# Modulation products in four column groups with a selector matmul, and the first norm's scale and shift kept as columns

## The chip, the cores and the metric

The kernel runs on one core of a Trainium2 chip. TensorE (PE) multiplies, VectorE (DVE) and ScalarE (ACT) work on tiles, GpSimd (POOL) and SyncE (SP) mostly start DMA transfers. The metric is the device time of one execution in microseconds, the median of several; lower is better.

## The reference

A two-layer backbone over 256 latent tokens (`x`) and 256 context tokens (`xc`), width D = 1024. What matters here is how each layer begins:

```python
for l in range(DEPTH):
    mx = jnp.split((s_lat @ w_mod[l] + b_mod[l])[:, None, :], 6, axis=-1)
    mc = jnp.split((s_ctx @ w_mod[l] + b_mod[l])[:, None, :], 6, axis=-1)
    hx = rmsnorm(x, g_mix[l]) * (1 + mx[1]) + mx[0]
    hc = rmsnorm(xc, g_mix[l]) * (1 + mc[1]) + mc[0]
    px = jnp.split(hx @ w_in[l], split_at, axis=-1)
    ...
    x = x + mx[2] * y_x
    h2x = rmsnorm(x, g_ffn[l]) * (1 + mx[4]) + mx[3]
    x = x + mx[5] * moe(...)
```

`s_lat` and `s_ctx` are one row each, so the modulation is a product of 2 x 1024 with 1024 x 6144 per layer: parts 0 to 5 of 1024 columns each. After `w_in` come a gated linear attention with four heads in two directions (GLA), a neighbourhood attention with six heads (NA), a depthwise convolution of 31 taps, `w_out`, the second norm, a router and an expert layer (MoE).

## The kernel before

Everything is float32, on one core. Each engine has its own instruction stream, written out in the order in which the engine runs it; semaphores join them. PE writes into four PSUM banks that are handed out in turn (`take`; a bank is waited for until its last reader is done), and four that are fixed.

**Modulation.** A unit is one 1024 x 256 piece of `w_mod` (1 MB), so a part has four units and there are 48 units in all. `mod_unit` (L1661) does a unit as eight products, one for each 128 rows of the weight, with the two columns `scol` as stationary operand; all add up in 2 rows x 256 columns of one bank. DVE adds them to bias rows (L1201) and after four units finishes the row (L1207 for the scale parts); POOL writes it to HBM (`modd`, L682) and loads it back, broadcast over all 128 partitions, into `rows`. The weight pieces come through a ring of three slots (`dring`, SP, L524); a slot is loaded again once its products are done.

**Start.** The eight units of layer 0's parts 1 and 0 come first on PE. Then the first norm: per tile of 128 tokens ACT sums squares (L439), DVE scales by the reciprocal root and the broadcast scale row (L1111), adds the shift row (L1115), PE transposes (L1675), ACT and DVE take the result out as a high part `hTh` and a remainder `hTl` (L452, L1124). SP loads the first piece of `w_in` only after the last broadcast rows have landed. Each weight piece is split in the same way (`sub_hi` L878 on ACT, `sub_lo` L1225 on DVE) before PE uses it (L1709, L1703). In layer 1 the norm is preceded by the gathers and sums of layer 0's experts.

**NA and GLA.** The other 24 units of layer 0 (its parts 2 to 5 and layer 1's 0 and 1) and 16 of layer 1 are spread over the NA steps, 24 in layer 0 and 12 in layer 1. In step n PE does the scores of step n+1 (L1746, L1747), the transposes of n (L1761), the step's modulation units, and the output product of n (L1768). DVE does the maximum of n+1 (L1309), a convolution tap (L1336), the copy of the transposes (L1318), the unit's L1201, the other taps, the output's scaling (L1325). ACT does the exponential of n+1 (L929).

Between the steps lie four GLA groups. A group begins on DVE with differences (L1368, ending with L1371); ACT takes eight exponentials of them (L942 to L952); DVE multiplies the first by k (L1374, "kint"), for which PE's transposes (L1782) wait; the rest follows. `na_between` puts steps at three places of each group: in layer 0 one in the first place (between the differences and kint), one in the second and two in the third; in layer 1 one, none and one. The first step of each group, which is the one that stands between the differences and kint, is called the **boundary step** here. What is left of the steps (8 in layer 0, 4 in layer 1) is the **tail**, where pieces of the convolution's and the GLA's norms are put between steps.

## Time and profile before

| | us |
|---|---|
| median of 3 runs | 2293.53 (2291.43 to 2293.77) |
| profiled execution, its span | 2290.7 |
| PE busy in the span | 2012.9 (88%) |
| DVE busy | 1615.7 (71%) |
| ACT busy | 1163.2 (51%) |

The profiled execution is given by its span alone, from its first to its last instruction; what a timed run has around it is not in it. A busy PE is one that has an instruction in flight, not one at its peak. Of the span, about 80 us lie before the first `w_in` product, 142 us are layer 0's projections, some 230 us its NA and GLA, and the MoE takes the largest part of each layer.

### The profile page before, as it was taken

The numbers are of one execution on the slowest core, as the hardware profiler recorded it, in microseconds if no ns is written. First come the engines' busy times: TensorE is split into PE (matmuls) and PEld (weight loads), VectorE is DVE, ScalarE is ACT, GpSimd is POOL, SyncE is SP. The second block draws the span as 40 slices with busy tenths as digits, with TensorE's granted clock in tenths as the row PEclk, the third lists the DMA queues.
The fourth block names the chain that finished last, engine by engine and source line by source line (L and its number), as shares of the span: only waits on it lengthen the run. The fifth ranks groups of instructions, "written<-read, shape, count | busy, mean of one in ns | idle before, by whom it ended". The sixth has DMA issues, their size and how long they took to land.

```text
span 2290.7 us, 28746 instructions
## 1 busy us (share of the span) xinstructions
PE 2012.9 (88%) x9444; PEld 1485.6 (65%) x9456; DVE 1615.7 (71%) x2021; ACT 1163.2 (51%) x1395; POOL 206.5 (9%) x286
## 2 busy tenths in 40 slices
PE   6799998993999999999995599889289999999993
PEld 2578454443777777777774487444277777777772
DVE  0444666534799999999995555663479999999994
ACT  0232211211677777777774243111167777777773
POOL 3300000002000000000001230000100000000000
PEclk9899888995999999999998799779689999999996
DMA  7741323561448999999984493228479999999963
GB/s 249 230 168 56 111 93 108 197 247 33 161 158 308 370 374 381 368 383 368 377 320 166 135 291 111 94 82 298 134 263 362 380 371 377 379 367 381 379 252 117
DMA packets 203587, 572.45 MB, mean 250 GB/s; under 512 B 16490, under 2 KB 82124, under 8 KB 203524
## 3 DMA queue, kind: packets, MB, share of 16 engines
q1 hardware_dynamic: 177108, 487.82, 57.7%
q0 software_dynamic: 21232, 64.92, 8.3%
q10 hardware_dynamic: 5184, 18.88, 2.0%
q8 instruction: 38, 0.62, 0.1%
q14 instruction: 25, 0.20, 0.0%
HBM read 527.79 MB, written 43.78 MB: 250 GB/s over the span
## 4 chain that ended last, share of the span: by engine, by line
PE 75%; DVE 12%; issue 5%; DMA 4%; ACT 3%; POOL 1%; DVEq 0%; POOLq 0%; ACTq 0%; SPq 0%
PE ps L1938 43%; PE ps L1661 7%; PE ps L1709 7%; PE ps L1703 4%; PE ps L1867 4%; DVE slab_lo L1589 2%; PE ps L1747 2%; ACT slab_hi L1015 1%; DMA dring<-in_w_mod 1%; DVE xT_lo L1598 1%; PE ps L1926 1%; PE ps L1802 1%; DVE xT_hi L1595 1%; DVE arena L1604 1%; DVE arena L1336 1%
## 5 line engine op out<-in xcount | busy, mean ns | idle before, releaser
L1589 DVE TENSOR_TENSOR slab_lo<-arena,slab_hi 128x1024 fp32r<-128x1024 f32 x816 | 969.9, 1221 | 102.2 <-ACT slab_hi L1015 96.3
L1015 ACT CAST slab_hi<-arena 128x1024 fp32r<-128x1024 f32 x816 | 847.7, 1052 | 357.8 <-PE ps L1938 322.8
L1938 PE MATMUL ps<-slab_hi,xT_hi 128*128 128x512 f32 x1088 | 349.6, 403 | 5.1 <-DVE xT_lo L1598 5.1
L1938 PE MATMUL ps<-slab_lo,xT_hi 128*128 128x512 f32 x1088 | 345.9, 399 | 0.0
L1938 PE MATMUL ps<-slab_hi,xT_lo 128*128 128x512 f32 x1088 | 344.7, 398 | 0.0
L1938 PEld LDWEIGHTS ps<-slab_lo,xT_hi 128*128 128x128 f32 x1088 | 207.1, 190 | 50.8
L1938 PEld LDWEIGHTS ps<-slab_hi,xT_lo 128*128 128x128 f32 x1088 | 206.6, 190 | 50.5
L1938 PEld LDWEIGHTS ps<-slab_hi,xT_hi 128*128 128x128 f32 x1088 | 204.4, 190 | 53.3 <-DVE xT_lo L1598 6.0
L1661 PE MATMUL ps<-dring,scol 128*2 128x256 f32 x768 | 200.3, 422 | 11.6 <-DMA dring<-in_w_mod 11.6
L1938 PE MATMUL ps<-slab_hi,hbT_hi 128*128 128x512 f32 x544 | 179.6, 412 | 27.6 <-DVE slab_lo L1589 19.9
L1938 PE MATMUL ps<-slab_hi,hbT_lo 128*128 128x512 f32 x544 | 173.0, 399 | 0.0
L1938 PE MATMUL ps<-slab_lo,hbT_hi 128*128 128x512 f32 x544 | 172.5, 398 | 0.0
L1225 DVE TENSOR_TENSOR sub_lo<-dring,sub_hi 128x768 fp32r<-128x768 f32 (+2 forms) x54 | 55.8, 1037 | 149.7 <-ACT sub_hi L878 149.7
L1661 PEld LDWEIGHTS ps<-dring,scol 128*2 128x2 f32 x768 | 67.5, 92 | 133.9 <-issue 59.4
L1938 PEld LDWEIGHTS ps<-slab_hi,hbT_hi 128*128 128x128 f32 x544 | 98.6, 191 | 61.2 <-DVE slab_lo L1589 33.7
L878 ACT CAST sub_hi<-dring 128x768 fp32r<-128x768 f32 (+2 forms) x54 | 48.2, 896 | 172.2 <-PE ps L1709 124.0
L808 POOL COPY idx<-idx 128x1 int32 x34 | 38.4, 1130 | 1052.1 <-PE ps L1920 1047.5
L1938 PEld LDWEIGHTS ps<-slab_lo,hbT_hi 128*128 128x128 f32 x544 | 103.3, 190 | 25.5
L1938 PEld LDWEIGHTS ps<-slab_hi,hbT_lo 128*128 128x128 f32 x544 | 103.5, 190 | 24.9
L929 ACT ACTIVATE arena<-ps,stat 128x512 f32<-128x512 f32 (+1 forms) x36 | 22.0, 612 | 183.4 <-DVE stat L1309 183.4
L1201 DVE TENSOR_TENSOR rows<-ps,rows 2x256 f32<-2x256 f32 x48 | 19.7, 412 | 133.2 <-PE ps L1661 132.7
L1709 PE MATMUL ps<-hT_hi,sub_hi 128*128 128x512 f32 (+2 forms) x240 | 92.6, 386 | 6.5 <-DVE sub_lo L1225 6.5
(254 smaller groups left out, 2341.5 us busy)
## 6 DMA issues: line engine op xcount, KB each, us to landing
arena<-in_w_gate SPq DMA_DIRECT2D x128, 1024.0 KB, 7.3
arena<-in_w_up SPq DMA_DIRECT2D x128, 1024.0 KB, 7.6
arena<-in_w_down SPq DMA_DIRECT2D x128, 1024.0 KB, 7.1
dring<-in_w_mod SPq DMA_DIRECT2D x48, 1024.0 KB, 5.2
dring<-in_w_in SPq DMA_DIRECT2D x12, 1536.0 KB, 12.1
yd<-arena ACTq DMA_DIRECT2D x34, 512.0 KB, 7.4
rows<-modd POOLq DMA_DIRECT2D x20, 512.0 KB, 6.6
yd<-zeros POOLq DMA_DIRECT2D x1, 10240.0 KB, 39.7
```

Of the source, the lines that this page charges most:

```text
L808: pool.tensor_copy(idx[:, 0:1], idx[:, bass.ds(i + 1, 1)]).then_inc(sem(f"m{l}_col"), 1)
L878: did(act.copy(hi, src), "sub_hi", l, n)
L1015: act.copy(split_of(n)[0], mring[:, u, half * D:(half + 1) * D]).then_inc(s["hi"], 1)
L1225: did(dve.tensor_tensor(lo, src, hi.bitcast(F32), ALU.subtract), "sub_lo", l, n)
L1336: did(dve.scalar_tensor_tensor(ca4[:, ct, 0:n, :], cp4[:, ct, 0:n, j:j + SEQ], ccol[:, ct, j:j + 1], ca4[:, ct, 0:n, :], ALU.mult, ALU.add ...
L1589: dve.tensor_tensor(lo, mring[:, u, half * D:(half + 1) * D], hi.bitcast(F32), ALU.subtract).then_inc(s["lo"], 1)
L1661: mm = pe.matmul(b[0:2, 0:MW], scol[:, kk, :], w[:, kk * MW:(kk + 1) * MW], start=kk == 0, stop=kk == KD - 1)
L1703: mm = pe.matmul(psum[t][:, 0:UW], h[:, kk, t * P:(t + 1) * P], w[:, k2, :], start=(kk, j) == (0, 0), stop=(kk, j) == (KD - 1, 2))
L1709: mm = pe.matmul(b[0:wd, 0:width], w[:, kk, :], h[:, kk, 0:width], start=(kk, j) == (0, 0), stop=(kk, j) == (KD - 1, 2))
L1747: mm = pe.matmul(b[:, 0:T - k0], nq3[r, h // 2, t * P:(t + 1) * P], nk3[r, h // 2, k0:T], start=not lat, stop=True, skip_group_check=True)
L1867: mm = pe.matmul(b[:, :], hT3[:, kk, t * P:(t + 1) * P], slabs(("out", l, kk // 3))[:, (kk % 3) * D + c * 512:(kk % 3) * D + (c + 1) * 512 ...
L1938: mm = pe.matmul(psum[base + c][:, :], x[:, at], w[:, c * 512:(c + 1) * 512], start=first and kk == 0, stop=last and kk == KD - 1)
```

## The change

Of the modulation:

- The stationary operand becomes 128 x 32 (`scol` with 30 columns of zeros), and product kk writes to the 32 PSUM rows of column group kk % 4. One product more, of 48 rows with a one-hot column, adds the bias (the whole of `b_mod` lies in 48 partitions of `crow`, with 1 added for the scale parts).
- ACT copies the 128 x 256 partial sums to SBUF (`mod_partial`), and PE adds the four groups with a 0/1 matrix `sum2` (`mod_sum`), in a bank of its own: as two rows for parts 2 to 5, as columns for parts 0 and 1.
- Parts 0 and 1 stay as columns in `mcol` and go to HBM no more; DVE's L1201 and L1207 become copies and small products.

Of the first norm: DVE only scales by the reciprocal root, PE transposes, both engines copy to `xnT`, and then, in 16 chunks of 128 x 256, ACT makes `hTh` as scale x + shift, and DVE computes the same and subtracts. At the start only two units come before the norm; the other six stand behind its transposes. SP no longer waits for broadcast rows before `w_in`.

```diff
-        scol = sb("scol", [P, KD, 2])
+        scol = sb("scol", [P, KD, 32])
...
+        def before_partial(ml, part, u):
+            n = mod_seq().index((ml, part, u))
+            return mod_seq()[n - 2] if n >= 2 else None
...
-                sp.wait_ge(*(past(f"comb{NT - 1}", l - 1) if l else past("rows_mix1", 0)))
+                if l:
+                    sp.wait_ge(*past(f"comb{NT - 1}", l - 1))
...
# ACT
+            def mod_partial(ml, part, u):
+                if before := before_partial(ml, part, u):
+                    act.wait_ge(*past("w_full", "msum", *before))
+                did(act.copy(partial(ml, part, u), full("mod", ml, part, u)[:, 0:MW]), "w_act", "mod", ml, part, u)
...
+                for kk in range(KD):
+                    for s_ in range(NT // NX):
+                        if (kk, s_) == (0, 0):
+                            act.wait_ge(*past("mcol", l))
+                            for t in range(NT):
+                                for c in range(2):
+                                    act.wait_ge(*emptied("ht", l, "mix", t, c))
+                        sl = slice(s_ * SEQ, (s_ + 1) * SEQ)
+                        did(act.activation(hTh[:, kk, sl], xnT3[:, kk, sl], ACT.Identity, scale=mcol[:, l, 0, kk, s_:s_ + 1],
+                                           bias=mcol[:, l, 1, kk, s_:s_ + 1]), "ht_hi", l, kk, s_)
...
                         if n + 1 < len(lst):
                             na_exp(n + 1)
+                        for ml, (part, u) in share(mod_units(l), n, len(lst)):
+                            mod_partial(ml, part, u)
# DVE
+                    if which == "mix":
+                        did(dve.tensor_scalar(buf, xres[:, t, :], stat[:, 28 + t:29 + t], None, ALU.mult), "h1", l, t)
+                        return
...
+                        did(dve.tensor_scalar(xnT3[:, kk, sl], xnT3[:, kk, sl], mcol[:, l, 0, kk, s_:s_ + 1],
+                                              mcol[:, l, 1, kk, s_:s_ + 1], ALU.mult, ALU.add))
+                        own()
+                        did(dve.tensor_tensor(hTl[:, kk, sl], xnT3[:, kk, sl], hTh[:, kk, sl].bitcast(F32), ALU.subtract),
+                            "ht_lo", l, kk, s_)
# PE, mod_unit
+                pe.matmul(b[0:32, 0:MW], ident[64:64 + DEPTH * 6 * MU, r:r + 1].to_broadcast([DEPTH * 6 * MU, 32]), brow,
+                          start=True, stop=False)
                 for kk in range(KD):
-                    mm = pe.matmul(b[0:2, 0:MW], scol[:, kk, :], w[:, kk * MW:(kk + 1) * MW], start=kk == 0, stop=kk == KD - 1)
+                    g = kk % 4
+                    mm = pe.matmul(b[32 * g:32 * g + 32, 0:MW], scol[:, kk, :], w[:, kk * MW:(kk + 1) * MW],
+                                   start=kk in (1, 2, 3), stop=kk >= 4)
                 full(mm, "mod", ml, part, u)
...
+            def mod_sum(ml, part, u):
+                b = take(pe, "msum", ml, part, u)
+                pe.wait_ge(*emptied("mod", ml, part, u))
+                x = partial(ml, part, u)
+                if as_columns(part):
+                    for i in range(2):
+                        mm = pe.matmul(b[:, 2 * i:2 * i + 2], x[:, i * P:(i + 1) * P], cst("sum2"), start=True, stop=True)
+                else:
+                    mm = pe.matmul(b[0:2, 0:MW], cst("sum2"), x, start=True, stop=True)
+                full(mm, "msum", ml, part, u)
...
                         for ml, (part, u) in share(mod_units(l), n, len(lst)):
                             mod_unit(ml, part, u)
+                            mod_sum(ml, part, u)
```

Two places show how instructions now stand. First ACT at the second GLA group of layer 0, before: the last step's exponential, the group's eight exponentials with a small one for the state factors (L942 to L952), the boundary step's exponential of the next step (L929), the copy for which the group's products wait (L954), and three more steps.

```order
L929 ACTIVATE arena,stat<-ps,stat 128x512 x3
L942 ACTIVATE arena<-arena 128x512
L945 ACTIVATE arena<-arena 128x4x64
L946 ACTIVATE arena<-arena 128x4x64
L945 ACTIVATE arena<-arena 128x8x32
L946 ACTIVATE arena<-arena 128x8x32
L947 ACTIVATE arena<-arena 128x512
L949 ACTIVATE arena<-arena 128x512
L950 ACTIVATE arena<-arena 128x512
L952 ACTIVATE stat<-arena 128x4
L929 ACTIVATE arena,stat<-ps,stat 128x512
L954 COPY arena<-ps 128x512
```

The same place of the changed kernel, from the same exponential on; L956 is what L942 was, L941 what L929 was, and L858 is the copy of the partial sums.

```order
L858 COPY arena<-ps 128x256
L956 ACTIVATE arena<-arena 128x512
L959 ACTIVATE arena<-arena 128x4x64
L960 ACTIVATE arena<-arena 128x4x64
L959 ACTIVATE arena<-arena 128x8x32
L960 ACTIVATE arena<-arena 128x8x32
L961 ACTIVATE arena<-arena 128x512
L963 ACTIVATE arena<-arena 128x512
L964 ACTIVATE arena<-arena 128x512
L966 ACTIVATE stat<-arena 128x4
L941 ACTIVATE arena,stat<-ps,stat 128x512
L858 COPY arena<-ps 128x256
```

The boundary step's copy of partial sums stands behind all the group's exponentials and behind the next step's.

Second PE in the steps of the first group of layer 0, before: scores, transposes, the unit's eight products, the output product, and (L1782) the group's transposes.

```order
L1761 MATMUL ps<-const,arena 128x128 x4
L1661 MATMUL ps<-dring,scol 2x256 x8
L1768 MATMUL ps<-arena 128x64 x4
L1782 MATMUL ps<-const,arena 128x128 x4
L1746 MATMUL ps<-arena,const 128x256
```

And there in the changed kernel (L1823 was L1761, L1831 was L1768, L1845 was L1782):

```order
L1823 MATMUL ps<-const,arena 128x128 x4
L1702 MATMUL ps<-crow,const 32x256
L1706 MATMUL ps<-dring,scol 32x256 x8
L1719 MATMUL ps<-arena,const 2x256
L1831 MATMUL ps<-arena 128x64 x4
L1845 MATMUL ps<-const,arena 128x128 x4
```

The unit has grown by the bias product and by the sum, and the sum stands directly behind the products whose copy it waits for.

## Rows read from the trace of the kernel before

**Rows 1.** Page, parts 1 and 5: busy time; the modulation products (busy, mean | idle before).

```profile
PE 2012.9 (88%) x9444; PEld 1485.6 (65%) x9456; DVE 1615.7 (71%) x2021; ACT 1163.2 (51%) x1395; POOL 206.5 (9%) x286
...
L1661 PE MATMUL ps<-dring,scol 128*2 128x256 f32 x768 | 200.3, 422 | 11.6 <-DMA dring<-in_w_mod 11.6
```

**Rows 2.** Busy time by stretch (stretch, length, busy by engine, clock, DMA share, GB/s).

```profile
80.00:222.00 142.00, 141.68 (x669) 120.09 (x669) 53.56 (x70) 40.68 (x55) 17.75 (x27) 0.99 0.43 148
```

**Rows 3.** Chain that ended last, 53 to 81 us: start, duration, what.

```profile
56.09 3.75 DMA rows<-modd
...
75.39 1.75 PE ps L1675 x8
...
79.21 0.97 DVE sub_lo L1225
...
80.32 0.77 PE ps L1709
```

**Rows 4.** In order of time: products before the first wait, and the last unit.

```profile
9.60 13.32 PE L1661 MATMUL ps<-dring,scol 128*2 128x256 f32 x48 [1.88 <-DMA dring<-in_w_mod]
...
49.66 3.61 PE L1661 MATMUL ps<-dring,scol 128*2 128x256 f32 x16 [1.29 <-DMA dring<-in_w_mod]
```

**Rows 5.** Instructions in order of time at the start; x loads by source line.

```profile
L543 SPq DMA_DIRECT2D xres<-in_x x1: 2792/2792/2792, 6.8 to 6.8; - x1
...
DMA to landing us min/median/max: 12.5/12.5/12.6
```

**Rows 6.** In order of time, boundary step of the third group, layer 0.

```profile
318.93 0.43 DVE L1371 TENSOR_SCALAR arena<-arena 128x512 f32<-128x512 f32 x1
...
319.39 0.63 ACT L942 ACTIVATE arena<-arena 128x512 f32<-128x512 f32 x1 [8.52 <-DVE arena L1371]
...
321.32 0.41 DVE L1201 TENSOR_TENSOR rows<-ps,rows 2x256 f32<-2x256 f32 x1
...
322.96 0.67 ACT L929 ACTIVATE arena<-ps,stat 128x512 f32<-128x512 f32 x1
...
323.18 0.67 DVE L1374 TENSOR_TENSOR arena<-arena 128x512 f32<-128x512 f32 x1
...
323.90 0.65 PE L1782 MATMUL ps<-const,arena 128*128 128x128 f32 x4 [1.47 <-DVE arena L1374]
```

**Rows 7.** Groups by form, DVE and ACT: xcount | busy, mean ns | idle before.

```profile
L1381 DVE TENSOR_TENSOR arena<-arena 128x256 f32<-128x256 f32 x32 | 11.3, 407 | 0.0
...
L945 ACT ACTIVATE arena<-arena 128x256 f32<-128x256 f32 x16 | 6.4, 400 | 0.0
```

**Rows 8.** Chain that ended last, layer 1: first projection, a boundary, w_out.

```profile
1292.02 35.07 PE ps L1709 x168
...
1459.97 1.13 PE ps L1782 x4
...
1574.42 5.80 DMA dring<-in_w_out
```

**Rows 9.** Chain that ended last, layer 0's NA steps and tail.

```profile
235.91 4.18 PE ps L1661 x16
...
408.82 3.54 PE ps L1661 x16
...
432.14 3.26 DVE arena L1443
...
438.92 1.10 PE ps L1768 x4
...
448.01 1.21 DVE rows L1207
```

**Rows 10.** In order of time: products into two column groups; a wait for an ACT copy.

```profile
287.78 0.88 PE L1790 MATMUL ps<-arena 128*64 128x96 f32 x16
...
1461.12 0.59 ACT L954 COPY arena<-ps 128x512 f32<-128x512 f32 x1 [6.16 <-PE ps L1782]
...
1461.85 0.91 PE L1790 MATMUL ps<-arena 128*64 128x96 f32 x8 [0.77 <-ACT arena L954]
```

More of the change, by code:

```diff
@@ L1102, in apply @@
                     s = t // NX
-                    scale, shift = norm_slots(l, which, s)
-                    if t % NX == 0:
-                        dve.wait_ge(*(past(f"rows_scale{s}", 0) if (l, which) == (0, "mix") else past(f"rows_{which}{s}", l)))
+                    if which == "ffn" and t % NX == 0:
+                        dve.wait_ge(*past(f"rows_{which}{s}", l))
                     if t >= 2:
@@ L1197, in mod_out @@
                 row, gain, at, gain_at = mod_rows(ml, part)
-                if u == 0:
-                    dve.wait_ge(*past(f"mrow{at}", ml, part, "bias"))
+                if u == 0 and part in (4, 5):
+                    dve.wait_ge(*past("modd", ml, part - 2))
                 sl = slice(u * MW, (u + 1) * MW)
-                did(dve.tensor_tensor(row[:, sl], full("mod", ml, part, u)[0:2, 0:MW], row[:, sl], ALU.add),
-                    "w_dve", "mod", ml, part, u)
+                did(dve.tensor_copy(row[:, sl], b[0:2, 0:MW]), "w_dve", "msum", ml, part, u)
@@ L1680, in _ @@
                     turn_rows(l, "mix", t)
[L1681 to L1683 removed]
+                if l == 0:
+                    for ml, part, u in mod_seq()[2:2 * MU]:
+                        mod_unit(ml, part, u)
+                        mod_sum(ml, part, u)
                 def sub_job(n):
```

214 lines of the change are left out of this document (112 added, 102 removed).

## The prediction

> **What bounds the kernel now.** First the page's busy times: PE has work in flight for 88% of the span, and the 384 modulation products (two records each) are 200.3 us of it [rows 1]. An average does not say where PE's time counts, so next the busy time by stretch: from 80 to 222 us PE is busy 141.68 of 142 us, with DMA at 0.43 [rows 2]. Whatever lets the projections start earlier is gained in full. Then the chain that ended last, for three places. At the start it runs through the broadcast of the shift row (3.75 us), the norm, the last transposes, ACT's and DVE's split of the first weight piece, and reaches the first projection at 80.32 us [rows 3]. In the NA steps it goes through PE and through almost every modulation unit. At the boundary step of each GLA group it goes through DVE. The MoE holds none of the changed lines, so I leave it as it is.
>
> **The start.** Now: three units from 9.60 us, the last unit from 49.66 to 53.3 us [rows 4], then the norm. After: `x` is issued at 6.8 us and lands 12.5 us later, at 19.3, `ctx` at about 22 [rows 5]. Two units are long done then. From 19.3 us on: two sums of squares, table load, root, and four tiles of scale and transpose. From the last unit at 53.3 to the last transpose at 77.1 [rows 3] the present norm takes 23.8 us, of which the two waits for broadcast rows and the second DVE pass of four tiles fall away; I take 16 us, so PE comes to the third unit at about 35. Units 3 and 4 have landed; units 5 to 7 are loaded only as slots come free, about 3 us apart from 37 us, and each takes, I estimate, some 7 us (`x` took 12.5 with five loads ahead of it) beside the 24 bias loads, which now run in this stretch. The last unit's sum is done at about 53, where the last product ends now. So the units are neither late nor early, and the norm lies in front of them. What remains behind them is the chunk pass: 16 times a DVE scale-and-shift and a subtraction. A 128x512 scale takes 0.43 us [rows 6]; half of that plus its fixed part gives 0.3. A 128x256 subtraction is 0.41 long [rows 7] and waits for the scale's end: 0.7 us a chunk, 11.2 us. ACT needs 16 x 0.40 [rows 7], 6.4 us at most, ahead of DVE, and splits the first weight piece meanwhile. So 53.3 + 0.6 + 11.2 + 0.97 (the split's DVE half [rows 3]) + 0.2 = 66.3 us against 80.32: **-14.0 us**. Bounds: -18, if the last unit comes at 49; -4, if it comes at 63 because six loads and the bias loads share the DMA.
>
> **Layer 1's start.** Four tiles save the scale row and the shift on DVE (2.5 us become about 0.7 each), but the chunk pass, 11.2 us, stands at the end where 5.2 us of remainders were spread over the norm. I get 1291.8 us for the first projection against 1292.02 [rows 8]: **0**, bounds -3 and +4.
>
> **The price of a unit.** Now a unit is 16 records in 3.54 us [rows 9], 0.22 us each for two passes of 256 columns. How products in four column groups run side by side, no row shows. The nearest is L1790, which writes alternately to two halves of 64 rows: 16 records of 96 columns would need 16 x 0.22 x 96/256 = 1.32 us in a row, and are over in 0.88 with the last one's tail of about 0.25 [rows 10]. So two halves do run together. With four groups the eight products are 16 x 0.22 / 4 = 0.88 us, plus bias 0.44 ahead of them, plus 0.25 for changes of array shape and the tail: 1.57 us. With two at a time it is 2.45, with none 4.2. I take 1.57, since two streams run fully together in the row. Rule in the Trainium skill (TensorE: Matmul & The Clock Gate, "Measured speedup vs the span model"): three column tiles measured 2.38 times, not 3. With that efficiency, an estimate, the eight products would be 1.12 us and the total some 7 us worse; the row here shows no such loss. A second one speaks against the change (TensorEngine Tiling (Array Packing), "Key Properties"): a change of tiling mode drains the engine. Each unit changes mode three times; my 0.25 holds that as far as rows show it.
>
> Behind the products PE waits for ACT's copy. The row: L954 takes 0.59 us for 512 columns and PE waited 0.77 us [rows 10]; for 256 columns 0.40 [rows 7], so 0.58. Then the sum, 0.44. Together 1.57 + 0.58 + 0.44 = 2.6 us against 3.54: **about 1.0 us less per unit** where PE sets the time and ACT is free. Behind PE in that wait stand the step's output product, and DVE's unit row and taps.
>
> **NA steps off the boundaries.** On the chain there are 12 such units in layer 0 (4.18 us the first [rows 9]) and 5 in layer 1. The part above 3.54 is cold clock, which I leave as it is: 17 x 1.0 = **-17.0 us**.
>
> **Boundary steps.** Here the order of ACT decides. Its copy stands behind the group's exponentials, and these wait for DVE's differences. The row of the third group: differences end 319.36, ACT starts at 319.39, the next step's exponential runs 322.96 to 323.6 [rows 6]. Only then can the copy run (to 324.1), PE's sum (324.25 to 324.85), DVE's unit row (to 325.3), two taps of 0.69, the output's scaling, kint (326.9), and PE's transposes at 327.6. They start at 323.90 now, where DVE had its unit row already at 321.32. That is **+3.7 us**, in full, since PE, DVE and ACT all wait in a row there. The units of these steps were under that cover, so their shortening gives nothing. Layer 0 has four (3.9, 3.7, 3.7, 3.7). In layer 1 the taps are half as wide and one boundary step has two units on PE ahead of its transposes at 1459.97 [rows 8], which hide part of ACT's delay: +2.6 there, and 3.7, 3.7, 3.6. Sum **+28.6 us**. Bounds: +16, if the copy gets in earlier than I count or kint is hidden behind the shorter wait; +40, if the longer stop of PE brings the low clock with it, at 1 to 1.5 us each (a unit at 4.18 against 3.54 lost 0.64, and the group's products stand behind it).
>
> **Tails.** Layer 0: four steps save 1.0 each; the two with ACT's table loads 0.5 together; in the step with DVE's long reciprocal (432.14, 3.26 us) PE waits until 438.92 [rows 9] and the copy comes behind the next exponential, +1.1: -3.4. Then DVE's last row L1207, 1.21 us on the chain [rows 9], and its L1201 shrink to columns: -1.5. Layer 1: six units, two in a step at the ends: -2.0, -1.2, and -1.7 where `w_out` sets the end (5.80 us behind the last product [rows 8], loaded as slots come free): -4.9. Together **-9.8 us**.
>
> **Sum.** -14.0 + 0 - 17.0 + 28.6 - 9.8 = -12.2 us. The profiled execution, 2290.7 us, becomes 2278.5; it lies 2.8 us below the median of the timed runs, so that median becomes 2281.3. I say **2281**. A measurement of this kernel can tell about 0.2%, 4.6 us, from no change.
>
> **The rivals.**
> 1. *No four-fold overlap*: groups run two at a time, or each stream's second pass holds back the next. Then a unit is 2.45 + 1.02 = 3.5 us; the 17 us vanish, the tails give 1.5 only, the start loses 5: -9 + 28.6 - 1.5 = +18, 2312. With no overlap at all (4.2 + 1.02 = 5.2 us) about 29 units on the path cost 1.7 each more: some 2360. For it: no row has four groups of this width. Against it: L1790. It decides from products of about 2.0 us on, where 32 units on the path eat the 12.2 us.
> 2. *The boundary costs little*: kint comes as now. Nothing in the order supports it, but waits that I chain may overlap: 2281 - 28.6 = 2253.
> 3. *The start gives nothing*: units 5 to 7 come at 63 us and later, since their slots wait for the norm, or the chunk pass takes 20 us instead of 11. Then +12, 2293, no change.
>
> **How the numbers follow.** Forecast (start and units gain, boundaries pay back more than half) 0.54; rival 1 with two at a time 0.11, with none 0.07; rival 2 0.14; rival 3 0.12; 0.02 for else. The likeliest case alone reaches from 2265 to 2292 (start -18 to -8, boundaries +20 to +36). The range takes in rivals 2 and 3 and most of the two-at-a-time one: 2254 to 2310. Faster: 0.54 x 0.95 + 0.14 + a third of rival 3 = 0.69. Slower: 0.18 and a little of the others, 0.20. Same: 0.11.
>
> **What the profile will show.** Right: first projection near 66 us; a unit's products in about 1.6 us of PE at full clock; a wait of 0.6 us before the sum; at boundaries ACT's copy directly behind an exponential that ends 4.3 us after the differences, and PE's group transposes some 8 us after them. Wrong: products of 2.4 us or 4.2; units landing after 60 us; kint within 5 us of the differences. What would upset the sum most is a clock that stays low in the NA steps because PE now stops in every one.

## The result and the profile after

The changed kernel takes 2363.49 us (median of 4 runs, 2358.83 to 2370.57) against 2292.48 us for the kernel before in the same comparison: ratio 1.0295, 95% interval 1.0274 to 1.0317. It is 3% slower. The forecast was 2281, with a range to 2310. The profiled execution has a span of 2359.5 us.

First the page's busy times of the changed kernel; they answer to [rows 1].

```profile
PE 2021.5 (86%) x9680; PEld 1513.1 (64%) x9680; DVE 1615.5 (68%) x2069; ACT 1189.3 (50%) x1467; POOL 186.8 (8%) x248
```

PE's busy time has not gone down, although the products of the units have. Where the span grew is seen from the places where each stage begins (first projection, first scores, first `w_out` product) in the two traces:

| stage | before | after | difference |
|---|---|---|---|
| start, to the first projection | 80.3 | 74.2 | -6.1 |
| layer 0's projections | 141.6 | 142.8 | +1.2 |
| layer 0's NA and GLA | 231.1 | 281.9 | **+50.8** |
| `w_out` and MoE, to layer 1's first projection | 838.9 | 838.8 | -0.1 |
| layer 1's projections | 124.2 | 125.1 | +0.9 |
| layer 1's NA and GLA | 164.2 | 185.5 | **+21.3** |
| the rest | 710.4 | 711.1 | +0.7 |

So the loss lies in the two NA and GLA stretches. Here is busy time by stretch for the kernel before in these two (stretch, length, busy time and instructions of PE, PE's weight loads, DVE, ACT and POOL, granted clock as a share of full speed, DMA share, GB/s):

```profile
222.00:453.00 231.00, 210.20 (x1326) 107.49 (x1334) 144.59 (x303) 44.28 (x107) 11.07 (x22) 0.87 0.37 119
1416.00:1580.00 164.00, 143.52 (x824) 74.18 (x826) 102.88 (x236) 35.65 (x79) 5.56 (x11) 0.81 0.35 114
```

And the same view of the changed kernel:

```profile
217.00:499.00 282.00, 230.87 (x1447) 131.35 (x1447) 142.22 (x302) 52.27 (x131) 5.26 (x10) 0.62 0.31 101
1463.00:1648.00 185.00, 143.56 (x890) 76.64 (x890) 103.22 (x236) 40.80 (x94) 3.68 (x7) 0.67 0.30 101
```

DVE and ACT have the same to do. The granted clock fell from 0.87 to 0.62 and from 0.81 to 0.67. TensorE's clock shows two levels here, 1.2 and 2.4 GHz; 0.62 means that three quarters of the stretch ran at the lower one. What that does to an NA step is to be seen in order of time (start, duration, what). First two steps of the changed kernel, the one at 254 us at 1.2 GHz and the one at 269 us at 2.4 GHz:

```profile
254.62 1.11 PE L1823 MATMUL ps<-const,arena 128*128 128x128 f32 x4
255.66 1.06 PE L1702 MATMUL ps<-crow,const 48*32 48x256 f32 x2
256.65 1.93 PE L1706 MATMUL ps<-dring,scol 128*32 128x256 f32 x16
259.23 1.01 PE L1719 MATMUL ps<-arena,const 128*2 128x256 f32 x2 [0.64 <-ACT arena L858]
260.16 1.97 PE L1831 MATMUL ps<-arena 128*128 128x64 f32 x8
...
269.49 0.66 PE L1823 MATMUL ps<-const,arena 128*128 128x128 f32 x4
270.07 0.62 PE L1702 MATMUL ps<-crow,const 48*32 48x256 f32 x2
270.62 1.07 PE L1706 MATMUL ps<-dring,scol 128*32 128x256 f32 x16
272.33 0.59 PE L1719 MATMUL ps<-arena,const 128*2 128x256 f32 x2 [0.64 <-ACT arena L858]
272.85 1.10 PE L1831 MATMUL ps<-arena 128*128 128x64 f32 x8
```

At 270 us the unit is what was forecast: eight products in 1.07 us, a wait of 0.64 us for ACT's copy, and 2.8 us from the bias product to the output product, against 3.54 [rows 9]. Four column groups do run side by side. At 256 us the same unit takes 4.5 us, and the other products of the step take 1.7 to 1.8 times as long too. That is the common case now. The trace holds a record of when the granted clock changed, the clock record. In the changed kernel it shows 41.0 us without a break at 1.2 GHz three times, each time from the stop of PE at one of layer 0's first three boundaries on; before, such pieces were 3.4 to 10.2 us long in this stretch.

Second, the boundary of layer 0's second group in the changed kernel, in order of time; it answers to [rows 6].

```profile
278.39 0.43 DVE L1409 TENSOR_SCALAR arena<-arena 128x512 f32<-128x512 f32 x1
...
278.85 0.63 ACT L956 ACTIVATE arena<-arena 128x512 f32<-128x512 f32 x1 [6.66 <-DVE arena L1409]
...
282.41 0.67 ACT L941 ACTIVATE arena<-ps,stat 128x512 f32<-128x512 f32 x1
...
283.07 0.36 ACT L858 COPY arena<-ps 128x256 f32<-128x256 f32 x1
283.57 1.01 PE L1719 MATMUL ps<-arena,const 128*2 128x256 f32 x2 [5.94 <-ACT arena L858]
...
284.69 0.41 DVE L1225 COPY rows<-ps 2x256 f32<-2x256 f32 x1 [3.94 <-PE ps L1719]
...
287.21 0.67 DVE L1412 TENSOR_TENSOR arena<-arena 128x512 f32<-128x512 f32 x1
...
287.93 1.11 PE L1845 MATMUL ps<-const,arena 128*128 128x128 f32 x4 [1.45 <-DVE arena L1412]
```

The order is the one the prediction followed: copy behind exponential, sum, unit row, taps, kint, transposes. They start 9.1 us behind the end of the differences (278.81). Over the eight boundaries this distance grew by 33.6 us (before 4.5 to 5.8, once 9.4; after 8.6 to 9.9, once 14.5); the forecast was 28.6.

Third, the start of the changed kernel in order of time.

```profile
55.10 1.03 PE L1702 MATMUL ps<-crow,const 48*32 48x256 f32 x2 [1.30 <-DMA dring<-in_w_mod]
...
58.63 0.99 PE L1717 MATMUL ps<-const,arena 128*128 128x2 f32 x4 [0.64 <-ACT arena L858]
...
60.64 0.41 DVE L1249 TENSOR_SCALAR arena<-arena,mcol 128x256 f32<-128x256 f32 x1 [0.82 <-ACT hT_hi L876]
61.09 0.43 DVE L1252 TENSOR_TENSOR hT_lo<-arena,hT_hi 128x256 fp32r<-128x256 f32 x1
...
73.19 1.82 DVE L1263 TENSOR_TENSOR sub_lo<-dring,sub_hi 128x768 fp32r<-128x768 f32 x2
...
74.24 0.77 PE L1771 MATMUL ps<-hT_hi,sub_hi 128*128 128x512 f32 x1 [14.62 <-DVE sub_lo L1263]
```

The last unit's sum ends at 59.6, 5.7 us later than I reckoned. Units 7 and 8 waited for their loads, and the last unit ran at 1.2 GHz: 4.5 us from the start of its bias product to the end of its sum, where a unit at 35.25 us took 2.8, so 1.7 of the 5.7 us are the clock. The chunk pass takes 12.6 us (60.64 to 73.19) and not 11.2. So the first projection comes at 74.2 and not at 66.3.

### The profile page after: what moved, and what is told of

It is laid out like the page before. It is cut to its first block, busy times and chain, and to the rows that moved or that the text cites. A ratio compares the mean times of both kernels' runs of the same rounds, so it can differ in the third digit from the quotient of the medians.

```text
span 2359.5 us, 29382 instructions
## 1 busy us (share of the span) xinstructions
PE 2021.5 (86%) x9680; PEld 1513.1 (64%) x9680; DVE 1615.5 (68%) x2069; ACT 1189.3 (50%) x1467; POOL 186.8 (8%) x248
## 4 chain that ended last, share of the span: by engine, by line
PE 73%; DVE 13%; issue 5%; ACT 4%; DMA 4%; POOL 1%; DVEq 0%; SPq 0%; ACTq 0%; POOLq 0%
PE ps L2001 42%; PE ps L1771 7%; PE ps L1762 4%; PE ps L1930 4%; PE ps L1706 2%; DVE slab_lo L1627 2%; PE ps L1865 2%; PE ps L1809 2%; ACT slab_hi L1029 1%; PE ps L1831 1%; DVE xT_lo L1636 1%; PE ps L1989 1%; DVE xT_hi L1633 1%; DVE arena L1642 1%; PE ps L1702 1%
## 5 line engine op out<-in xcount | busy, mean ns | idle before, releaser
L2001 PEld LDWEIGHTS ps<-slab_hi,xT_lo 128*128 128x128 f32 x1088 | 205.9, 189 | 49.5
L2001 PE MATMUL ps<-slab_hi,hbT_hi 128*128 128x512 f32 x544 | 178.9, 410 | 28.3 <-DVE slab_lo L1627 20.6
L941 ACT ACTIVATE arena<-ps,stat 128x512 f32<-128x512 f32 (+1 forms) x36 | 22.0, 611 | 180.8 <-DVE stat L1347 180.8
L1771 PE MATMUL ps<-hT_lo,sub_hi 128*128 128x512 f32 (+2 forms) x240 | 92.6, 386 | 0.0
L1771 PE MATMUL ps<-hT_hi,sub_lo 128*128 128x512 f32 (+2 forms) x240 | 92.6, 386 | 0.0
L1930 PE MATMUL ps<-dring,arena 128*128 128x512 f32 x192 | 83.0, 593 | 3.4 <-DMA dring<-in_w_out 2.0
```

What stands on the lines that cost most here:

```text
L1771: mm = pe.matmul(b[0:wd, 0:width], w[:, kk, :], h[:, kk, 0:width], start=(kk, j) == (0, 0), stop=(kk, j) == (KD - 1, 2))
L1930: mm = pe.matmul(b[:, :], hT3[:, kk, t * P:(t + 1) * P], slabs(("out", l, kk // 3))[:, (kk % 3) * D + c * 512:(kk % 3) * D + (c + 1) * 512 ...
L2001: mm = pe.matmul(psum[base + c][:, :], x[:, at], w[:, c * 512:(c + 1) * 512], start=first and kk == 0, stop=last and kk == KD - 1)
```

## The experiments

One table for all kernels that ran. The stretch is layer 0's NA and GLA from the first scores to the first `w_out` product; the clock is that of the same stretch by the view of busy time. Each median stands beside that of the kernel before from the same comparison, which is why the ratios and not the medians are to be compared. The expectations call the changed kernel's clock 0.63 to 0.65, worked out from the clock record; the view of the stretch says 0.62.

| kernel | stretch, us | clock | median | before | ratio, 95% interval |
|---|---|---|---|---|---|
| before | 231.1 | 0.87 | | 2292.5 | |
| changed | 281.9 | 0.62 | 2363.5 | 2292.5 | 1.0295 (1.0274 to 1.0317) |
| e1_filler8 | 259.3 | 0.82 | 2338.9 | 2294.8 | 1.0195 (1.0176 to 1.0214) |
| k4_filler3 | 243.9 | 0.79 | 2323.5 | 2297.0 | 1.0117 (1.0100 to 1.0134) |
| e2_rows_one_group | 253.6 | 0.77 | 2311.9 | 2294.8 | 1.0082 (1.0065 to 1.0099) |
| e3_sum_later | 274.3 | 0.63 | 2342.2 | 2294.8 | 1.0192 (1.0166 to 1.0218) |
| e4_copy_first | 271.3 | 0.64 | 2354.9 | 2294.8 | 1.0262 (1.0243 to 1.0281) |
| g1_own_bank | 265.4 | 0.63 | 2327.0 | 2295.4 | 1.0131 (1.0107 to 1.0155) |
| m3_own_bank_fill3 | 249.7 | 0.75 | 2312.4 | 2296.5 | 1.0077 (1.0053 to 1.0101) |
| g3_own_bank_fill8 | 250.6 | 0.85 | 2322.6 | 2295.4 | 1.0111 (1.0090 to 1.0131) |
| k3_one_group | 280.6 | 0.87 | 2375.4 | 2297.0 | 1.0345 (1.0318 to 1.0371) |
| k1_half_units | 202.3 | 0.82 | 2248.5 | 2297.0 | 0.9789 (0.9773 to 0.9806) |
| m1_groups_alone | 249.7 | 0.62 | 2263.9 | 2296.5 | 0.9866 (0.9844 to 0.9888) |
| m2_two_products | 246.5 | 0.63 | 2253.4 | 2296.5 | 0.9824 (0.9799 to 0.9850) |
| t_split | 281.9 | 0.62 | 2341.4 | 2295.4 | 1.0198 (1.0174 to 1.0222) |
| h1_best | 238.6 | 0.89 | 2282.3 | 2295.4 | 0.9951 (0.9931 to 0.9972) |
| m4_groups_best | 236.9 | 0.83 | 2288.4 | 2296.5 | 0.9968 (0.9955 to 0.9982) |
| h2_best_fill | 234.8 | 0.91 | 2271.1 | 2297.0 | 0.9876 (0.9858 to 0.9894) |

### Does the clock cost the time, or do the waits? Work added

**e1_filler8.** Eight products of the zero tile between a unit's products and its sum:

```diff
                 b = take(pe, "msum", ml, part, u)
+                if (ml, part) not in MOD_EARLY:
+                    for _ in range(8):
+                        pe.matmul(b[:, :], zeros[:, 0:P], zeros[:, :], start=True, stop=True, skip_group_check=True)
                 pe.wait_ge(*emptied("mod", ml, part, u))
```

> The changed kernel, and in each of the 40 units between the NA steps eight more products of a zero tile (bf16, 128x512, about 0.21 us each at 2.4 GHz) between the unit's products and its sum: 1.7 us of PE work more per unit, of which 0.6 us lie in the wait for ACT's copy. Theory (less streamed work on PE lets the granted clock fall, 0.63 in layer 0's NA steps against 0.87 before, and the low clock costs the time): the clock comes back to 0.8 or more there, the stretch from the first scores to the first w_out product takes about 260 us instead of 282.6, and the total falls by about 20 us. Rival (the time is lost by the waits and by the order of the engines, the clock only follows): 40 units get 1.1 to 1.8 us longer each, the total rises by 45 us or more.

Work was added to PE, and the kernel became faster: 2338.9, ratio 1.0195 against 1.0295. The stretch is 259.3 us where 260 was expected.

```profile
215.50:474.70 259.20, 223.87 (x1616) 116.90 (x1638) 141.87 (x302) 52.11 (x131) 5.47 (x10) 0.82 0.33 110
```

So the rival falls: the low clock costs time here and is no mere companion of the waits.

**k4_filler3.** The same with `range(3)`.

> The first filler kernel with three zero products instead of eight per unit, 0.64 us at 2.4 GHz, about as long as PE waits there for ACT's copy. Theory: part of the clock comes back (0.68 to 0.78 in layer 0's NA steps), at almost no price in PE time, 2350. If a short filler does nothing to the clock: 2360 to 2370.

It does more than expected: ratio 1.0117, layer 0's stretch 38 us shorter than in the changed kernel. The row of layer 0's stretch:

```profile
216.00:459.90 243.90, 202.29 (x1498) 107.52 (x1518) 142.15 (x302) 52.29 (x131) 5.26 (x10) 0.79 0.36 117
```

Three products are 0.64 us at 2.4 GHz, and in a step at the lower clock they fill the gap in which PE waited for the copy (in order of time; the trace holds two of the three zero products of this unit):

```profile
251.94 1.93 PE L1706 MATMUL ps<-dring,scol 128*32 128x256 f32 x16
254.20 1.06 PE L1715 MATMUL ps<-zeros 128*128 128x512 bf16 x2 [0.33 <-issue]
255.19 1.01 PE L1722 MATMUL ps<-arena,const 128*2 128x256 f32 x2
256.13 1.36 PE L1834 MATMUL ps<-arena 128*128 128x64 f32 x8
```

In the changed kernel the output product at 260.16 us (L1831) still takes 1.97 us at the low clock. Here the same eight records (L1834) take 1.36 us: the clock record has the rise to 2.4 GHz at 256.9 us, within them.

### The waits taken away

**e3_sum_later.** `mod_sum` moved from behind `mod_unit` to behind the step's output product.

> The changed kernel, with the sum of the partials behind the step's output product instead of ahead of it, so that PE works while ACT copies. Theory (clock): the waits of 0.6 us before 40 sums are gone, 20 to 25 us less in all, while the clock stays low (0.6 to 0.7) since PE's work is the same; 2340. Rival (the waits pull the clock down): the clock comes back to 0.85 and the total falls by 50 us or more.

Ratio 1.0192, 2342 us, as the theory had it; the clock stays at 0.63.

**e4_copy_first.** On ACT, the first `mod_partial` of a boundary step ahead of the wait for the differences (`copies` calls it for the first of the step's units; the later place leaves that unit out):

```diff
                 for n_g, (d, f) in enumerate(GROUPS):
+                    for n in na_steps(l, n_g, 0):
+                        copies(n, slice(0, 1))
                     act.wait_ge(*past("diffs", l, d, f))
```

> The changed kernel, with ACT's copy of the partial sums of the eight boundary steps ahead of the group's exponentials instead of behind them and behind the next step's exponential. My forecast priced that place at 3.7 us each, 28.6 us in all, in time alone: then 28 to 34 us less, near 2331, and the clock as low as in the changed kernel. Rival (PE's stop of some 6 us at each boundary is what brings the low clock for the 40 us behind it): layer 0's four stretches at the low clock shrink, its mean clock rises from 0.63 to 0.8, and the total falls by 60 us or more. Third (short units alone bring the clock down): clock 0.63 still, 30 us less.

All three expectations miss in the time: ratio 1.0262, only about 8 us less (1.0295 - 1.0262, of 2293). Layer 0's stretch became 10.6 us shorter and layer 1's 5.8 us longer (191.3 us, clock 0.62). The low clock stayed, as the first and the third had it. The order of time at the second group of this kernel tells why so little came:

```profile
274.28 0.59 PE L1724 MATMUL ps<-arena,const 128*2 128x256 f32 x2 [0.64 <-ACT arena L858]
...
276.79 0.41 DVE L1230 COPY rows<-ps 2x256 f32<-2x256 f32 x1
...
278.99 0.19 ACT L941 ACTIVATION_READ_ACCUMULATOR arena<-ps,stat 128x1 f32 x1
279.23 1.97 PE L1836 MATMUL ps<-arena 128*128 128x64 f32 x8 [4.36 <-ACT arena L941]
...
282.18 1.12 PE L1850 MATMUL ps<-const,arena 128*128 128x128 f32 x4 [0.98 <-DVE arena L1417]
```

The sum is early now (274.28), but the output product (L1836) waits 4.36 us for the next step's exponential. The sum takes a bank of the ring of four, so a step takes five banks where it took four, and the output product gets the bank that the next step's scores still hold. That is a second wait of the change which I had not seen, and it is hidden behind the first.

**g1_own_bank.** Both edits (the copies of all units of a boundary step come first), and the sum goes into the bank of its own products: `b = bank_of(("mod", ml, part, u))` in place of `take(pe, "msum", ml, part, u)`.

> The changed kernel with three waits taken out: ACT's copy stands ahead of a boundary group's exponentials, the sum stands behind the step's output product, and the sum goes into the bank of its own products instead of a bank of the ring, so that the output product no longer takes over the bank of the next step's scores and waits for its exponential. Boundaries should then stand as in the kernel before (group transposes 4.5 to 5.5 us behind the differences, 9.4 in layer 1's step with two units) instead of 8.6 to 14.5. Theory (short units keep the clock low whatever the waits): layer 0's clock stays below 0.75, 33 us come from the boundaries and 15 to 20 from the waits, 2310. Rival (the waits and stops pull the clock down): clock back at 0.85 and 2275 or less.

Ratio 1.0131. The boundaries come 6.3 to 8.7 us behind the differences, once 14.5, and not at 4.5 to 5.5 as expected. The late sum now holds up DVE's unit row: at the third group the output product and the sum ran at 1.2 GHz, and the row came at 332.02, 5.0 us behind the differences against 2.0 before the change. In the boundary step with two units one wait of 4.76 us is still there, since two units take two banks of the ring and the step again takes five:

```profile
1486.10 1.97 PE L1837 MATMUL ps<-arena 128*128 128x64 f32 x8 [4.76 <-ACT arena L941]
```

The clock is still 0.63:

```profile
214.60:480.00 265.40, 222.38 (x1440) 128.44 (x1447) 141.41 (x302) 52.69 (x131) 5.26 (x10) 0.63 0.33 108
```

So taking out the three waits, as far as this does it, gives some 38 us (1.0295 - 1.0131, of 2293), and the clock is low without them too. PE still stands there, though: 4.1 us ahead of the output product at the third group. Whether such stops are what keeps the clock down is settled below, by k3_one_group and the kernels behind it.

**m3_own_bank_fill3, g3_own_bank_fill8.** The same kernel with three or eight zero products ahead of each unit.

> The kernel without the three waits (g1_own_bank, 2327, clock 0.65) with three zero products ahead of each unit. If the three fillers of k4_filler3 worked because they filled PE's wait for the copy, here, where that wait is gone, they do little: clock below 0.72, 2320. If their work counts wherever it stands: clock 0.8, 2290.

> The same as the kernel without the three waits, and eight products of a zero tile (0.21 us each at 2.4 GHz) ahead of each of the 40 units between NA steps. Theory (the clock needs the work): clock 0.85 or more in layer 0's NA steps; a unit is then 1.7 + 2.2 = 3.9 us of PE against 3.54 before the change, so about 2300, a little slower than the kernel before and 35 to 40 us faster than the first filler kernel. If the clock did not come from the work: 40 x 1.7 = 68 us slower than the kernel without the filler.

With three the stretch is 249.7 us at 0.75, with eight 250.6 at 0.85. The filler raises the clock also where no copy is waited for (0.63 to 0.75 and 0.85), which is the second reading; both totals (2312 and 2323) are some 20 us above what was expected. Eight buy the clock and give it back in PE time. In time the place matters: three products a unit gave 12 us here (1.0131 to 1.0077), ahead of the unit, where they delay what follows, and 41 us in k4_filler3 (1.0295 to 1.0117), in the wait for the copy. Layer 0's stretch is even shorter there, with the waits (243.9), than here without them (249.7).

### What of the unit brings the clock down

**k3_one_group.** All stays as changed, but `g = 0` for the 40 units between NA steps (copy and sum of 32 rows).

> The changed kernel, with the 40 units between the NA steps in one column group instead of four: bias product, ACT's copy, the wait and the sum all stay, at the same places; the products take 3.5 us instead of 1.07 at 2.4 GHz. Theory: the clock is back at 0.85 or more, and with 5.2 us per unit instead of 3.54 and boundaries 4 us longer layer 0's stretch takes about 231 + 24 x 1.5 + 16 = 283 us at nearly full clock, against 281.9 at clock 0.64: four groups then gave nothing at all in these steps. Rival (column groups save their time as I counted): 40 x 2.4 us slower than the changed kernel where PE sets the time, 50 to 90 us.

```profile
216.90:497.50 280.60, 241.63 (x1439) 128.53 (x1447) 141.66 (x302) 52.30 (x131) 5.26 (x10) 0.87 0.31 102
```

Undoing the four groups alone costs some 12 us in all and, in layer 0's stretch, nothing: 280.6 us at clock 0.87 against 281.9 at 0.62. This splits the 50.8 us. At the clock of the kernel before, bias product, copy, sum, waits and boundaries cost 49.5 us (280.6 - 231.1). Four groups should then have given back 2.57 us (3.64 us of products here against 1.07) for each of the 20 units off the boundary steps, by estimate some 50 us; in layer 0 the low clock took all of it. In layer 1 it did not: there the four groups gave back 17.3 us of an estimated 28, 2.57 us for each of the 11 units off the boundary steps (202.8 us at clock 0.81 here, 185.5 at 0.67 in the changed kernel).

It also settles the rival that PE's stops keep the clock down. By the rows shown PE stood for 39.0 us of layer 0's stretch here (280.6 - 241.6) at clock 0.87, and for 32.1 us in m1_groups_alone below at 0.62. In the clock records of these kernels the clock falls around PE's stop at a boundary; what differs is how long it then stays at 1.2 GHz. At layer 0's boundaries that was 10.2 us each time here, with stops of 2.4 to 3.7 us; 6.8 to 13.7 us in k1_half_units, with stops of 1.8 to 4.6 us; but 30.7 to 37.5 us in m1_groups_alone and m2_two_products, with stops of 2.0 to 5.0 us. So stops of like length were followed by short pieces in one kernel and by long ones in another, and the stop alone does not set how long the clock stays down.

**e2_rows_one_group.** Parts 2 to 5 (32 of the 40 units) in one group of two rows behind the bias product, copied out by DVE; no copy by ACT and no sum for them:

```diff
+                if not as_columns(part):
+                    pe.matmul(b[0:2, 0:MW], ident[64:64 + DEPTH * 6 * MU, r:r + 1].to_broadcast([DEPTH * 6 * MU, 2]), brow,
+                              start=True, stop=False)
+                    for kk in range(KD):
+                        mm = pe.matmul(b[0:2, 0:MW], scol[:, kk, 0:2], w[:, kk * MW:(kk + 1) * MW], start=False, stop=kk == KD - 1)
```

> The changed kernel, with the units of parts 2 to 5 (16 in each layer) as eight products in one column group of two rows behind the bias product, copied out by DVE straight from the products' bank; no copy by ACT and no sum for them. Parts 0 and 1 and the first norm stay as changed. Theory (the clock falls where the units became short): the clock of layer 0's NA steps is back near 0.87 up to the last 8 steps; layer 0's stretch 245 us instead of 282.6, layer 1's 173 instead of 186, total about 50 us less, near 2310. Rival (the columns norm or its start costs the time): within 10 us of the changed kernel.

Ratio 1.0082, 2312 us where 2310 was expected. Boundaries are back at 4.6 to 5.2 us in layer 0. The rows of the two stretches:

```profile
214.00:467.60 253.60, 227.39 (x1407) 115.96 (x1414) 141.87 (x302) 46.77 (x115) 5.26 (x10) 0.77 0.34 113
1429.00:1602.10 173.10, 149.64 (x855) 73.44 (x858) 102.99 (x236) 35.43 (x79) 3.65 (x7) 0.84 0.33 110
```

The clock record has 34.1 us at 1.2 GHz in one piece, from 431 to 465 us, which is where the last steps still have their units in four groups.

**k1_half_units.** The kernel before, its 40 units with `range(4)` for `range(KD)`, which leaves out half of each modulation sum; the stages outside the NA stretches keep their length.

> The kernel before the change, with one edit: the 40 units between the NA steps use only the first four of their eight products, so half of each modulation sum is left out. Nothing else moves: no copy, no sum, no wait, no bank. 40 units lose 1.77 us of PE at 2.4 GHz, 71 us of PE work, of which some 32 units stood on the chain (57 us). Theory (PE's work in those steps holds the clock up): the clock of layer 0's NA steps falls from 0.87 to about 0.7 and takes back most of the 57 us; the total lies within 20 us of the kernel before. Rival (the clock in the changed kernel fell for the waits): clock stays at 0.8 or more, total 50 us less.

Here the theory in its simple form falls: less work alone hardly brings the clock down. Half units of 1.8 us leave it at 0.82, and 28.8 of the 42.5 us taken from layer 0 are gained (in layer 1 20.3 of 28.3, at 0.76 against 0.81).

```profile
224.90:427.20 202.30, 171.25 (x1135) 96.41 (x1143) 145.11 (x303) 44.37 (x107) 11.13 (x22) 0.82 0.42 137
```

**m1_groups_alone, m2_two_products.** Both are e2_rows_one_group with other products in its 32 units: all eight in four groups, of which DVE copies the first two rows only, or two of the eight in one group (`range(2)`). These left-out terms alter the routing and shorten the expert layer by 28 us (809 us from the first `w_out` product to layer 1's first projection, against 837), so only the NA stretches are compared.

> The kernel e2_rows_one_group (2312, layer 0's NA steps 253.6 us at clock 0.79) with the 32 units of parts 2 to 5 as eight products in four column groups, and DVE still copying the two rows of the first group alone, so three quarters of each of these sums are left out. No copy by ACT, no sum, no wait: only the products' form differs. Theory A (four groups at once keep the clock down): clock 0.65 to 0.7, layer 0's stretch not shorter than 250 although 2.4 us of PE per unit are gone; total 2300 or more. Theory B (their shortness or the waits): clock above 0.8 if the waits did it, total 2260.

> The same kernel e2_rows_one_group with only the first two of the eight products in the 32 units, 0.88 us of PE in one group instead of 3.54; six of eight terms are left out. Theory A (it is the four groups): clock near 0.8 as with half units, and 32 x 2.6 us less PE work, of which some 55 us show: 2255. Theory B (units this short keep the clock down, in whatever form): clock 0.65 to 0.7 and 2290 or more, like m1_groups_alone.

Layer 0's stretch, first of m1, then of m2:

```profile
213.80:463.50 249.70, 217.64 (x1415) 131.09 (x1415) 142.28 (x302) 47.02 (x115) 5.29 (x10) 0.62 0.35 114
```

```profile
215.20:461.70 246.50, 213.75 (x1223) 124.98 (x1223) 142.19 (x302) 46.75 (x115) 5.29 (x10) 0.63 0.35 116
```

The two agree, at 0.62 and 0.63 against 0.77, with no copy by ACT, no sum and no added wait in 16 of the 24 units. Theory A falls, and theory B stands as to the clock: not the form in four groups brings it down but the short unit, in either form. m2 took 16 x 2.66 = 42.6 us of PE work out of layer 0's steps, as much as k1 (42.5), and gained 7.1 us where k1 gained 28.8. In layer 1, where all 16 units became short, the clock fell as well, but less was lost by it:

```profile
1397.90:1549.60 151.70, 126.42 (x859) 71.92 (x859) 103.25 (x236) 35.56 (x79) 3.89 (x8) 0.69 0.36 122
```

```profile
1395.30:1540.60 145.30, 120.06 (x668) 65.92 (x667) 102.96 (x236) 35.54 (x79) 4.25 (x9) 0.71 0.38 127
```

Against e2_rows_one_group (173.1 us at 0.84) m2 gained 27.9 us there of the same 42.6, with the clock down to 0.71, and m1 21.5. So the low clock does not always take the whole gain, and why layer 0 lost nearly all of it and layer 1 a third is not shown. Two things differ between k1 and m2, the size of what is left of a unit and the kernel around it, whose last 8 steps in layer 0 hold units in four groups with copy and sum. The sizes are close: at 2.4 GHz the next product starts 1.82 us behind the unit's first in k1 (262.48 to 264.30 us), and 1.62 us in m2 with its bias product (308.20 to 309.82) and in m1. No run varied the size alone, so what else made 0.82 of the one and 0.63 of the other, and how short is too short, stays open.

### Versions that gain

**t_split.** The changed kernel; the first weight piece is split within the pass over the chunks:

```diff
# ACT
                                            bias=mcol[:, l, 1, kk, s_:s_ + 1]), "ht_hi", l, kk, s_)
+                    if kk == 3:
+                        sub_high(0)
# DVE
                             "ht_lo", l, kk, s_)
+                    if kk == 1:
+                        sub_low(0)
```

> The changed kernel, with the split of the first weight piece put into the pass over the 16 chunks (ACT's half behind chunk 8, DVE's behind chunk 4) instead of behind it, so that the first projection needs four chunks and not sixteen. The first projection should come at about 65 us instead of 74.2 and at 9 us less in layer 1; PE then follows DVE at 1.6 us per pair of chunks while its own products for a pair take 2.6 us at 1.2 GHz, so all of it is gained: 2345. Rival (the weight piece lands late, or DVE behind becomes the bound): 5 us or less per layer.

Ratio 1.0198. In order of time at its start, PE's first projection follows DVE's split, and the chunks go on beside it:

```profile
63.11 0.81 ACT L879 CAST sub_hi<-dring 128x768 fp32r<-128x768 f32 x1
...
63.96 0.96 DVE L1250 TENSOR_TENSOR sub_lo<-dring,sub_hi 128x768 fp32r<-128x768 f32 x1 [0.83 <-ACT sub_hi L879]
64.83 0.41 DVE L1260 TENSOR_SCALAR arena<-arena,mcol 128x256 f32<-128x256 f32 x1
65.02 0.77 PE L1773 MATMUL ps<-hT_hi,sub_hi 128*128 128x512 f32 x1 [6.14 <-DVE sub_lo L1250]
```

The first projection comes at 65.0, as expected, and in layer 1 8.3 us less lie ahead of it; 2.1 and 4.5 us of it are given back within the projections. Another 7.4 us come in layer 1's NA stretch. The granted clock was 0.70 there against 0.67; why, no run shows, as nothing there was edited.

**h1_best.** The start as changed with the early split; units between NA steps as before the change, parts 0 and 1 of layer 1 in one group with bias product, a copy of two rows and a late sum in the unit's own bank.

> The parts that the runs so far speak for: the start as changed, with the early split of the first weight piece; between the NA steps the units as before the change (one group of two rows, parts 2 to 5 with their bias added by DVE and without a copy and a sum). Parts 0 and 1 of layer 1 keep bias product, copy of two rows and a sum behind the output product. Against the kernel before: -15 at the start, -8 at layer 1's start, +7 for the bias products and sums of eight units, the rest as before with the clock at 0.87: 2278, 0.7% faster. If the early split gains 5 us or less per layer: 2288.

2282.3, ratio 0.9951 (0.9931 to 0.9972). Layer 0's stretch took 7.5 us more than before the change, as expected; the early split again gave back part in the projections.

**h2_best_fill.** And five zero products before the wait for kint:

```diff
+                    b = take(pe, "kt", l, d, f)
+                    for _ in range(5):
+                        pe.matmul(b[:, :], zeros[:, 0:P], zeros[:, :], start=True, stop=True, skip_group_check=True)
                     pe.wait_ge(*past("kint", l, d, f))
-                    b = take(pe, "kt", l, d, f)
```

> The kernel with the changed start and the units as before the change (2282), and five zero products (1.07 us at 2.4 GHz) in each of the eight boundary steps, where PE waits for the multiplied keys ahead of the group's transposes. If the short stretches at the low clock behind the boundaries (7 and 3 us per group) come from that wait, they shrink: 10 us less, 2272. If the filler only fills: the same within 3 us.

2271.1, ratio 0.9876 (0.9858 to 0.9894), the fastest of all and 1.2% faster than the kernel before. The rows of its two NA stretches:

```profile
210.00:444.80 234.80, 215.09 (x1392) 114.16 (x1403) 141.13 (x302) 46.92 (x115) 7.14 (x14) 0.91 0.37 122
1405.40:1564.10 158.70, 137.88 (x839) 71.03 (x847) 102.66 (x236) 35.44 (x79) 6.18 (x13) 0.89 0.38 124
```

Filler at a place where PE stands raised layer 1's clock from 0.81 to 0.89 and took 3.8 and 5.5 us out of the two stretches; by the medians of the two comparisons the gain over h1_best is 11 us, by the ratios 17, and the two profiled executions differ by 4.4, since the last stage, which was not edited, took 4.7 us more in this one. This kernel's single runs scatter more than others' (2263.8 to 2277.6), and the profiled one is the slowest of them.

**m4_groups_best.** k4_filler3 with the early split and the same five products.

> The four-group form at its best so far: k4_filler3 (2323) with the early split of the first weight piece (22 us less in t_split, of which 7 came from layer 1's NA steps by the clock) and five zero products in each boundary step's wait for the multiplied keys. Sum: 2323 - 18 - 10 = 2295, and so still not below the kernel with the old units and the same two edits, 2271.

2288.4, ratio 0.9968 (0.9955 to 0.9982): four groups with all this beat the kernel before by 0.3%, and lose by 0.9% to the old units with the same help. That is not the four groups at their best: this kernel still has the three waits. m3_own_bank_fill3, without them, was 0.4% faster than k4_filler3 (1.0077 against 1.0117), and no run joins it to the two edits.

## Why the prediction was wrong

- **The unit's price.** Right, at 2.4 GHz: 1.07 us for the products and 0.64 us of wait; 2.76 us from one unit to the next at the start (35.25 to 38.01 us) against 2.6. The Trainium skill (TensorE: Matmul & The Clock Gate, "Measured speedup vs the span model") gives three column tiles 2.38 times. This trace shows less loss for four: the products' 3.54 us became 1.07, 3.3 times less with the tail in both. Rival 1 is out.
- **The boundaries.** Right in mechanism and nearly in size: +33.6 us against +28.6. In k3_one_group, at the clock of the kernel before, the same distances grew by 30.3, so some 3 us of the rest are the low clock. The five banks a step, which would have held PE up in the same place, I had missed. Rival 2 is out.
- **The start.** The mechanism was right, the gain 6.1 us for 14.0. Mis-sized were the last unit (59.6 for 53.9 us, for its load and the clock) and the chunk pass (12.6 for 11.2, and 0.8 us until ACT's first chunk was ready). Rival 3 is out too.
- **Layer 1's start.** Right in the number: 0 forecast, -0.1 measured. Its chunk pass took 12.6 us there too, for 11.2, so another term was off the other way, and part of the agreement is luck.
- **The step that failed** stands under "NA steps off the boundaries": "The part above 3.54 is cold clock, which I leave as it is: 17 x 1.0". The clock was taken as a property of the place, and was a result of the work that the change removes. Beside the boundaries' 33.6 us the two stretches grew by 38.5 us (50.8 + 21.3 - 33.6), where -17.0 and most of -9.8 us were forecast; the tails are in these 38.5 us and were not measured by themselves. I named the case in the last sentence ("a clock that stays low in the NA steps"), gave it a cause that does not decide it (that PE stops) and no chance, and a price only at the boundaries (1 to 1.5 us each). Taking most of the added waits away left the clock at 0.63 (g1_own_bank), taking the work back in brought it to 0.82 (e1_filler8), and leaving the waits and undoing only the short products brought it to 0.87 (k3_one_group). The evidence was in view: in layer 0's NA steps of the kernel before the clock was 0.87, so already part of the time at the lower level, and the unit with 3.54 us [rows 9] was the largest piece of PE's work in an NA step.
- A sum that does not come out: from its own terms (start -18 to -8, boundaries +20 to +36) the likeliest case reaches from 2269 to 2295, and not from 2265 to 2292.
- The Trainium skill (TensorE: Matmul & The Clock Gate, "What's actually happening" in the part on the clock gate) says of the clock: "the default state is throttled, and activity releases the throttle". The filler runs agree: 0.62 became 0.79 with 0.64 us of zero products a unit.

## What to carry to other kernels

Before making an engine's work shorter in a stretch where its clock is already partly down, ask what holds the clock up there: if it is the work to be removed, part or all of the gain may be paid back by everything else at the lower clock (all of it in layer 0 here, a good third in layer 1, by estimate). A cheap test is filler, some products of zeros where PE waits; if the kernel gets faster, its clock is a cost to be reckoned, and filler may be a good edit (9 to 17 us in h2_best_fill for three lines). And count the banks of a ring when an instruction is added to a step: the wait may fall on another instruction.

## What was not expected of the hardware

- Three zero products a unit (0.64 us at 2.4 GHz, 40 units) made the changed kernel about 41 us faster (1.0295 to 1.0117); eight made it 23 us faster (1.0195).
- 42.5 us of PE work taken out in pieces of 1.8 us per unit gave 28.8 us in layer 0 (clock 0.87 to 0.82); 42.6 us taken out in pieces of 2.7 us gave 7.1 in layer 0 (0.77 to 0.63) and 27.9 in layer 1 (0.84 to 0.71).
- The low clock came in pieces of 41.0 us from each of layer 0's first three boundaries on, against 3.4 to 10.2 before, each followed by 13.7 us at 2.4 GHz. After stops of PE of like length at a boundary (some 3 us) it lasted 10.2 us in k3_one_group and 37.5 us in m2_two_products.
